# Expert tiles of neighbouring pairs interleaved, with split residual gathers and a later finish

**Trace summary.** One profiled execution on the slowest core, in us unless ns is written; L12 is line 12 of the kernel. 1 busy time (PEld: TensorE's weight loads), 2 busy tenths in 40 slices (PEclk: granted clock), 3 DMA queues, 4 the chain that ended last, 5 costly groups with the idle time before them and its releaser, 6 DMA issues.

```text
span 3342.9 us, 73661 instructions; the slowest of 8 cores (3261.2 to 3342.9 us)
## 1 busy us (share of the span) xinstructions
PE 2691.3 (81%) x27780; PEld 1412.3 (42%) x27780; DVE 1494.1 (45%) x2494; ACT 1345.6 (40%) x2639; POOL 884.8 (26%) x1101
## 2 busy tenths in 40 slices
PE   2878989989998967756998999877770878888886
PEld 2424444444444445534444455443440433334433
DVE  5324555565556654434344333232336344344444
ACT  5424555555555544433222222232220344344444
POOL 0111222241243442211000011000002455555655
PEclk9988999999999978876999999988885888999999
DMA  8676657666656558894797398489993568777664
GB/s 240 122 123 106 120 96 124 118 99 127 118 108 113 102 102 133 130 202 83 183 218 229 58 112 120 147 152 197 190 210 101 214 239 281 262 251 244 248 243 159
DMA packets 153673, 536.80 MB, mean 161 GB/s; under 512 B 39504, under 2 KB 56656, under 8 KB 127216
## 3 DMA queue, kind: packets, MB, share of 16 engines
q0 software_dynamic: 85744, 346.52, 50.0%
q1 hardware_dynamic: 62976, 152.01, 17.0%
q10 hardware_dynamic: 4608, 33.56, 3.0%
HBM read 710.06 MB, written 293.08 MB: 300 GB/s over the span
## 4 chain that ended last, share of the span: by engine, by line
PE 54%; DMA 19%; issue 11%; DVE 8%; ACT 4%; POOL 3%; SPq 2%; DVEq 0%; ACTq 0%; POOLq 0%
PE bk L471 54%; DMA h_s<-big 5%; DMA big<-h_s 4%; DMA big<-h_s,big 3%; DMA rkv_s<-big 2%; DMA big<-w_kv 2%; SPq L2415 2%; DVE big L1788 1%; POOL big L2225 1%; DVE big L2006 1%; DMA big<-w_out 1%; DMA big<-x 1%; ACT big L1229 1%; POOL big L2233 1%; DVE big L1706 0%
## 5 line engine op out<-in xcount | busy, mean ns | idle before, releaser
L471 PE MATMUL bk<-big 64*64 64x64 bf16 (+8 forms) x27524 | 2659.3, 270 | 625.5 <-issue 82.6
L471 PEld LDWEIGHTS bk<-big 64*64 64x64 bf16 (+5 forms) x27524 | 1380.0, 111 | 1900.7 <-issue 1073.2
L1558 DVE TENSOR_TENSOR big<-bk,big 128x256 bf16<-128x256 f32 x256 | 108.0, 422 | 289.8 <-PE bk L471 289.5
L1643 DVE TENSOR_TENSOR big<-bk,big 128x512 f32<-128x512 f32 x128 | 85.2, 688 | 339.7 <-PE bk L471 280.5
L1229 ACT ACTIVATE big<-big 128x512 bf16<-128x512 f32 x128 | 80.5, 629 | 385.9 <-DVE big L1643 382.3
L2006 DVE TENSOR_TENSOR big<-big 128x2048 f32<-128x2048 f32 x48 | 110.0, 2294 | 156.6 <-DMA big<-h_s,big 154.8
L1363 ACT ACTIVATE big<-bk 128x512 bf16<-128x512 f32 x96 | 57.1, 595 | 298.8 <-PE bk L471 296.0
L1160 ACT ACTIVATE big<-bk 128x512 bf16<-128x512 f32 x192 | 114.2, 595 | 130.0 <-PE bk L471 127.1
L2012 DVE SCALAR_TENSOR_TENSOR big<-big 128x2048 f32<-128x2048 f32 x48 | 112.8, 2351 | 104.1 <-POOL big L2254 100.0
L1382 ACT ACTIVATE big<-bk,big 128x512 f32<-128x512 f32 x192 | 131.8, 689 | 56.9 <-PE bk L471 56.0
L1468 DVE SCALAR_TENSOR_TENSOR big<-bk,big 128x512 f32<-128x512 f32 (+1 forms) x108 | 80.7, 747 | 155.8 <-ACT big L1055 89.0
(11 more groups left out here) (166 smaller groups left out, 2474.1 us busy)
## 6 DMA issues: line engine op xcount, KB each, us to landing
big<-x SPq DMA_DIRECT2D x32, 1024.0 KB, 8.4
wgb<-wg_l POOLq DMA_DIRECT2D x64, 512.0 KB, 14.1
wub<-wu_l POOLq DMA_DIRECT2D x64, 512.0 KB, 12.0
wdb<-wd_l POOLq DMA_DIRECT2D x64, 512.0 KB, 12.2
h_s<-big ACTq DMA_DIRECT2D x32, 1024.0 KB, 15.7
rkv_s<-big SPq DMA_DIRECT2D x96, 256.0 KB, 7.2
big<-rkv_s SPq DMA_DIRECT2D x96, 256.0 KB, 8.1
big<-w_in POOLq DMA_DIRECT2D x34, 512.0 KB, 9.5
```

The lines of the kernel that those rows point to most:

```text
L471: return pe.e.matmul(o, lhsT=lhsT, rhs=rhs, start=start, stop=stop)
L1558: dve.e.tensor_tensor(out=Wn[:, :, 64:128], in0=r3(bank("p_lb", i, n)[:, 0:256], 4), in1=Wc[:, :, 64:128], op=ALU.add).then_inc(*tick("wp" ...
L1643: dve.e.tensor_tensor(out=hb[tt % 3][:, ds_], in0=bank("p_pj", st, tt, db), in1=hb[tt % 3][:, ds_], op=ALU.add).then_inc(*tick("hadd", st, ...
```

**Timings so far.**

- time, median of 3 executions: 3342.91 us (3312.82 to 3534.54)
- profiled execution, its time: 3344.88 us
- its span (slowest core, core 4): 3342.9 us; other cores 3261.2 to 3320.3 us
- mean granted TensorE clock, core 4: 0.909
- busy: PE, DVE, ACT, POOL: 2691.3, 1494.1, 1345.6, 884.8 us
- DMA: 536.80 MB, mean 161 GB/s

**Task.**

```python
def _hier_moe(hn, ...):                 # 16 experts, D = 2048, MOE_FF = 512
    ...                                  # top-1 group of 4, then top-2 experts inside it
    out = jnp.zeros_like(t)
    for e in range(MOE_EXPERTS):
        hid = jax.nn.silu(t @ w_gate[e]) * (t @ w_up[e])
        out = out + gates[:, e:e + 1] * (hid @ w_down[e])
    return out.reshape(B, S, D)

h = h + _hier_moe(rmsnorm(h, norm_ffn_g), ...)
return rmsnorm(h, norm_final_g)
```

**Patch.** The 48 tiles are walked in another order, a fixed list in which the last tile of a pair comes after the next pair has begun, and weight loads follow from that list. The token rank by which the first and second expert of a token are told apart follows the new order (a constant row of turn numbers). The residual is gathered twice for each tile into different buffers: rows of first experts from `h2_s`, summed and stored to `h1_s`, and rows of second experts from `h1_s`, summed, normed and stored to `out`. Square, root, final product and store of a tile come 3 or 4 steps after its products, the two sums 2 and 3 steps after.

```diff
@@ -20,7 +20,16 @@
 WORDS = 51200
 NPAIR = 16
 NTILE = 3 * NPAIR
-NCST = 1280
+NCST = 1344
+TILES = [(0, 0), (0, 1), (1, 0), (0, 2), (1, 1)]
+for _j in range(2, NPAIR, 2):
+    TILES += [(_j, 0), (_j, 1), (_j - 1, 2), (_j, 2), (_j + 1, 0), (_j + 1, 1)]
+TILES += [(NPAIR - 1, 2)]
+assert len(TILES) == len(set(TILES)) == NTILE
+COLUMN = [2 * j + k if k < 2 else 2 * NPAIR + j for j, k in TILES]
+LOADS = {}
+for _t, (_j, _k) in enumerate(TILES):
+    LOADS.setdefault((_j, _k // 2), max([-1] + [t for t in range(_t) if TILES[t][0] % 2 == _j % 2]))
 
 LORA = [(4096, 128), (4224, 128), (4352, 32)]
 PLAN = [("lora", 0), ("lora", 1), ("lora", 2)] + [("rkv", b) for b in (8, 0, 16)]
...
@@ -433,13 +444,14 @@
         wsets = [[ald.bf16(8192) for _ in range(3)] for _ in range(2)]
         xsls = [alg8.bf16(D) for _ in range(2)] + [ald.bf16(D) for _ in range(3)]
         NXS = len(xsls)
-        sbs = [alg8.bf16(512) for _ in range(2)]
-        hids = [alg8.bf16(512) for _ in range(2)]
-        hTs = [r3(alt.bf16(512), 4) for _ in range(2)]
-        XTs = [r3(alt.bf16(D), 16) for _ in range(2)]
-        yos = [alt.f32(D) for _ in range(3)]
-        hrs = [alt.f32(D) for _ in range(3)]
-        junk3 = alt.bf16(D)
+        sbs = [mc8[:, i * 256:(i + 1) * 256].bitcast(BF16) for i in range(2)]
+        hids = [big[:, i * 256:(i + 1) * 256].bitcast(BF16) for i in range(2)]
+        hTs = [r3(big[:, 512:768].bitcast(BF16), 4), r3(alt.bf16(512), 4)]
+        XTs = [r3(alg8.bf16(D), 16), r3(alt.bf16(D), 16)]
+        yos = [alt.f32(D) for _ in range(2)]
+        has = [alt.f32(D) for _ in range(2)]
+        hbs = [alt.f32(D) for _ in range(3)]
+        junks = [y[:, 0:D // 2].bitcast(BF16) for y in yos]
 
         def unit(u):
             hp, q = divmod(u, NQ)
@@ -461,8 +473,7 @@
             return (gi * 8 + tq * 2 + db) % 2
 
         def trow(t):
-            j, k = divmod(t, 3)
-            return 2 * j + k if k < 2 else 32 + j
+            return COLUMN[t]
 
         RW_END = [("gn6", NU - 1), ("sn", 4 * NI - 1), ("p_y", 4 * NI - 1), ("s32", 4 * NI - 1), ("p_g", NU - 1), ("GL", NU - 1), ("vpev", 31, 1)]
 
@@ -956,7 +967,7 @@
             m.then_inc(*tick("p_xt", t, q4))
 
         def pe_product(t, m_):
-            j, k = divmod(t, 3)
+            j, k = TILES[t]
             kind, back = (("p_gg", "silu"), ("p_uu", "hid"))[m_]
             w = r3(wsets[j % 2][m_], 16)
             pb, was = take("all", (kind, t), (back, t))
...
@@ -1375,43 +1386,40 @@
             act.e.activation(out=hTs[t % 2], in_=r3(bank("p_ht", t), 4), func=AF.Copy).then_inc(*tick("hta", t))
 
         def act_gated(t):
-            if t >= 3:
-                act.wait_ge(*at("ost", t - 3))
+            if t >= 2:
+                act.wait_ge(*at("hsb", t - 2))
+                act.wait_ge(*at("hsq", t - 2))
             for db in range(4):
                 act.wait_ge(*at("p_yy", t, db))
-                act.e.activation(out=yos[t % 3][:, db * 512:(db + 1) * 512], in_=bank("p_yy", t, db), func=AF.Copy,
+                act.e.activation(out=yos[t % 2][:, db * 512:(db + 1) * 512], in_=bank("p_yy", t, db), func=AF.Copy,
                                  scale=gat[:, trow(t):trow(t) + 1]).then_inc(*tick("ya", t, db))
 
         def act_square(t):
-            act.wait_ge(*at("hsum", t))
+            act.wait_ge(*at("hsb", t))
             if t > 0:
                 act.wait_ge(*at("hsq", t - 1))
             if t >= 3:
                 act.wait_ge(*at("hout", t - 3))
-            act.e.activation(out=junk3, in_=hrs[t % 3], func=AF.Square, scale=float(D ** -0.5), accum_out=hst_[t % 3][:, 0:1]).then_inc(*tick("hsq", t))
+            act.e.activation(out=junks[t % 2], in_=hbs[t % 3], func=AF.Square, scale=float(D ** -0.5), accum_out=hst_[t % 3][:, 0:1]).then_inc(*tick("hsq", t))
 
         def act_experts():
             act.wait_ge(*at("decoded"))
             act.wait_ge(*at("p_inv"))
             for q4 in (1, 3):
                 act_xt(0, q4)
-            for t in range(NTILE + 1):
-                k = t % 3
-                if k != 1 and t >= 3:
-                    act_square(t - 3)
+            for t in range(NTILE + 3):
                 if t + 1 < NTILE:
                     act_xt(t + 1, 1)
                 if t < NTILE:
                     act_silu(t)
-                if t > 0:
+                if 0 < t <= NTILE:
                     act_turned(t - 1)
-                if k == 0 and t >= 3:
-                    act_square(t - 2)
+                if t >= 3:
+                    act_square(t - 3)
                 if t + 1 < NTILE:
                     act_xt(t + 1, 3)
-                if t > 0:
+                if 0 < t <= NTILE:
                     act_gated(t - 1)
-            act_square(NTILE - 1)
 
         def scalar_program():
             act.wait_ge(*at("consts", 7))
@@ -1956,10 +1964,8 @@
             tt_(lo32, lo32, pos12, ALU.add)
             tt_(step[:, :, 0:48], step[:, :, 0:48], step[:, :, 1:49], ALU.subtract)
             mark("step")
-            ts_(late32, hi32, 32.5, ALU.is_gt)
-            ts_(key32, hi32, -63.5, ALU.add)
-            tt_(key32, key32, late32, ALU.mult)
-            tt_(key32, key32, hi32, ALU.add)
+            tt_(turned, step[:, :, 0:48], turns.unsqueeze(1).to_broadcast([128, 32, 48]), ALU.mult)
+            red_(key32, turned)
             tt_(late32[:, 0:16], key32[:, 0:16], key32[:, 16:32], ALU.is_gt)
             ts_(late32[:, 16:32], late32[:, 0:16], -1.0, ALU.mult, 1.0, ALU.add)
             for c2 in range(2):
@@ -2000,39 +2006,38 @@
                 dve.wait_ge(*at("p_ht", t - 2))
             dve.e.tensor_tensor(out=hids[t % 2], in0=bank("p_uu", t), in1=sbs[t % 2], op=ALU.mult).then_inc(*tick("hid", t))
 
-        def dve_sum(t):
+        def dve_first(t):
             dve.wait_ge(*at("ya", t, 3))
-            dve.wait_ge(*at("hg", t))
-            dve.e.tensor_tensor(out=hrs[t % 3], in0=yos[t % 3], in1=hrs[t % 3], op=ALU.add).then_inc(*tick("hsum", t))
+            dve.wait_ge(*at("ha", t))
+            dve.e.tensor_tensor(out=has[t % 2], in0=yos[t % 2], in1=has[t % 2], op=ALU.add).then_inc(*tick("hsa", t))
+
+        def dve_last(t):
+            dve.wait_ge(*at("ya", t, 3))
+            dve.wait_ge(*at("hb", t))
+            dve.e.tensor_tensor(out=hbs[t % 3], in0=yos[t % 2], in1=hbs[t % 3], op=ALU.add).then_inc(*tick("hsb", t))
 
         def dve_out(t):
             st = hst_[t % 3]
             dve.wait_ge(*at("hroot", t))
             dve.wait_ge(*at("gain", 2))
-            dve.e.scalar_tensor_tensor(out=yos[t % 3], in0=hrs[t % 3], scalar=st[:, 2:3], in1=gBt, op0=ALU.mult, op1=ALU.mult).then_inc(*tick("hout", t))
+            dve.e.scalar_tensor_tensor(out=hbs[t % 3], in0=hbs[t % 3], scalar=st[:, 2:3], in1=gBt, op0=ALU.mult, op1=ALU.mult).then_inc(*tick("hout", t))
 
         def dve_experts():
             for q4 in (0, 2):
                 dve_xt(0, q4)
-            for t in range(NTILE + 1):
-                k = t % 3
+            for t in range(NTILE + 3):
+                if 2 <= t < NTILE + 2:
+                    dve_first(t - 2)
                 if t + 1 < NTILE:
                     dve_xt(t + 1, 0)
-                if k != 1 and t >= 3:
-                    dve_out(t - 3)
+                if t >= 3:
+                    dve_last(t - 3)
                 if t + 1 < NTILE:
                     dve_xt(t + 1, 2)
                 if t < NTILE:
                     dve_hid(t)
-                if k == 0 and t >= 3:
-                    dve_out(t - 2)
-                elif k == 1 and t >= 3:
-                    dve_sum(t - 2)
-                elif k == 2:
-                    dve_sum(t - 2)
-                    dve_sum(t - 1)
-            dve_sum(NTILE - 1)
-            dve_out(NTILE - 1)
+                if t >= 3:
+                    dve_out(t - 3)
 
         def vector_program():
             dve_start()
@@ -2218,8 +2223,8 @@
 
             def weights(j, b, ms):
                 for m in ms:
-                    c = 16 * b + j
-                    t = 3 * j + 1 if b else 3 * (j - 2) + 2
+                    c = NPAIR * b + j
+                    t = LOADS[j, b]
                     if t >= 0:
                         pool.wait_ge(*(at("p_gg", t) if m == 0 else at("p_uu", t) if m == 1 else at("p_yy", t, 3)))
                     pool.e.indirect_dma_start(out=wsets[j % 2][m], out_offset=None, in_=wbf[m], in_offset=bass.IndirectOffsetOnAxis(ap=widx[:, c:c + 1], axis=0),
@@ -2233,18 +2238,27 @@
                     pool.e.indirect_dma_start(out=xsls[t % NXS], out_offset=None, in_=hn_s, in_offset=bass.IndirectOffsetOnAxis(ap=tidx[:, c:c + 1], axis=0),
                                               bounds_check=rows_max, oob_is_err=False).then_inc(*land("xl", t, slot=t % NXS))
 
-            def residual(t):
+            def first_residual(t):
                 c = trow(t)
+                if t >= 2:
+                    pool.wait_ge(*at("hf", t - 2))
```

(93 more changed lines are left out.)

**Outcome.** New time over old: 1.023, so slower.

The changed kernel takes 3401.05 us, median of 4 executions (3381.93 to 3415.61), against 3327.86 us for the kernel before on the same chip: a ratio of 1.023, 95% interval 1.0186 to 1.0274. It is slower; whether by more than 2% the interval leaves open. The profiled execution took 3400.32 us, its slowest core 3398.7 us; the median cores of the two dies took 3377.7 and 3377.8 us at clocks of 0.910 and 0.908. In the kernel before they had 0.913 on both dies, so the clock is not what changed.

What follows compares the result with a forecast made beforehand. PE was taken to set the pace only between waits: 102 us of waits removed, less 25 for POOL's new loop, 12 for the tail and 3 for the ranking, gives 62 us, from 3343 to 3281 us, range 3235 to 3345.

Steps and rivals of the forecast that it cites:

- DVE and POOL are busy 42 and 55%, so neither fills: Expert part: an added sum of 2.29 us on DVE and issue of 1.40 us on POOL a tile fill neither engine.
- A new loop of store, landing and gather, 13.6 us a tile: On POOL, first-row store, its landing and the waiting gather take 13.6 us against PE's 12.6 busy, giving back 25 us.
- Most of 73.8 + 28.2 = 102 us of PE's waits go: PE, expert part: waits of 73.8 us for turned hidden rows and 28.2 us for up weights mostly go away.
- The ranking costs about 3 us: Ranking, where PE idled 79.2 us before: the change makes it about 3 us longer.
- The way to the other side: POOL's loop: store landings grow to some 13 us under steadier DMA load, loop 15.8 us a tile, time about 3385 us.

**Why the prediction was wrong.**

**The outcome and its main cause.** 3281 us and a gain were forecast; the kernel got slower, 3401 us against 3328, ratio 1.023. The main cause is POOL's serial pass over a tile. The root of a tile's square sum, computed on POOL, releases the final product on DVE, the store that waits for that product stood at the head of POOL's next pass, and the next root at its end, so that the wait for the product and all of POOL's issues add up to one ring of 15.9 us a tile, where the kernel before went at 14.3 us a tile on its median core (16.0 in the changed kernel, long passes included). Moving only that store further back in the pass took the ring to 13.2 us and the ratio from 1.023 to 1.0047. Adding two 0.57 us instructions to POOL's pass lengthened the ring by 1.0 us and cost 30 to 50 us. By the sums of POOL's own rows (gathers, scatters, weight loads, roots, over the expert part) its busy time rose from 415.5 to 498.3 us and its idle time fell from 395.5 to 373.1, together by 60.4 us, and the span of the profiled core rose by 55.8.

**"DVE and POOL are busy 42 and 55%, so neither fills."** This is the step that failed: the prediction took the added sum and gather as free, because both engines were idle nearly half of the time or more, and it followed one loop of POOL's waits, not POOL's whole program through one pass. A busy share says nothing of an engine that waits in program order inside a ring. POOL was busy 60% in the changed kernel, and its normal pass had hardly any slack. The 82.8 us of added busy time were also more than the 1.4 us an issue that the prediction counted (48 x 1.4 = 67, measured 56.1 for the new gather itself): output stores and weight loads were stretched, by 41.4 and 37.4 us, because they now ran beside DVE's two sums, while roots and first-row stores lost 32.0 and 17.3 us of such stretches. With the first sum cut to 64 columns the weight issues fell from 1.9 to between 1.04 and 1.13 us. Of the 93 issues that began while one of DVE's two sums ran, 92 ended 0.86 to 0.92 us after the sum. The Trainium skill, on the page "SBUF — State Buffer", section "SBUF: two separate sides", says that VectorE and GpSimd share a port pair under an exclusive lock, which a VectorE instruction with two SBUF inputs takes against a GpSimd instruction that reads SBUF, so that the other fully blocks. The trace agrees in that such issues outlast the sum, with 2.29 and 2.49 us for issues of 1.0 us.

**"A new loop of store, landing and gather, 13.6 us a tile."** The wrong loop: the prediction gave the pace of the changed kernel to a store of first rows, its landing and the gather that waits for it. The landings did shorten, from 10.8 to 7.0 us, and POOL's waits for them fell from 115.8 to 35.1 us. With those waits taken away (three buffers for the first gather, and the second one reading the old residual without waiting) the kernel took 3421 and 3432 us, no less than with them. That loop was never the general pace; POOL's ring, at 15.9 us, was slower.

**"Most of 73.8 + 28.2 = 102 us of PE's waits go."** The wait for the turned hidden rows did go, as the square stands behind them. But PE's idle time rose by 54 us all the same, from 212.5 to 267.0, as the copies of the next tile's rows, on ACT and DVE, now stand behind work that waits for POOL (58.3 and 41.4 us of PE's waits). The larger lead of weight loads brought nothing: PE's waits for up, gate and down weights, from 2600 us to the end, were 28.2 + 8.6 + 5.6 = 42 us before and 26.6 + 24.3 + 11.0 = 62 us after. With the old order in the changed kernel the gate weights alone cost 87.7 us on PE and the ratio was 1.0172 (1.0094 to 1.0249), no clear difference from the 1.023 with the new: the new order trades those waits for six passes of 21 to 24 us on the profiled core, the one looked at behind two passes with the DMA engines at 0.98 and 0.99.

**"The ranking costs about 3 us."** It cost 7.3 us of PE's wait (79.2 to 86.5), a small miss.

**The way to the other side.** The prediction's strongest way to a loss was that landings of stores grow to 13 us, which makes its loop 15.8 us and the time 3385 us. That time and that loop came near the 3401 and 15.9 us measured by luck: the landings were 7.0 us.

**What stays open.** With the store moved, the kernel is still not faster than the one before (1.0013 to 1.0081). The trace of that kernel names two candidates for the rest: the stretched issues, and about 99 us of waits for landings at the first gather, mostly in six long passes. How much of the time each is worth was not settled: with the store moved and those waits taken away too, the ratio was 1.0109 (1.0038 to 1.0181). The moved store with the old order of the tiles, in which no long pass appeared, was not run.

**What to carry to other kernels.**

Before moving work between engines, write down the ring through every in-order engine: what one pass waits for, what it releases, and where in the pass each stands. Where that ring sets the pace, a wait at the head of a pass for something that the end of the last pass released costs its full latency in every pass, however low the engine's busy share; put the store of a finished tile where its input has long been ready. And when DVE gets more two-input work, count the issues on POOL that will run beside it.

**What the runs showed of the hardware.**

In the changed kernel an indirect gather or scatter of 128 rows cost POOL 1.0 us of issue and 0.3 us to the next, and mostly 1.9 to 2.5 us where it began beside a 2.29 us DVE sum of two on-chip operands; it then ended about 0.9 us after the sum. With the first sum cut to 64 columns, a store that began 0.17 us after the other sum (2871.61 against 2871.44) took 3.03 us. Moving a store in the program only moved the stretch: with the output store later in the pass its mean fell from 1915 to 1018 ns, and that of the gather for rows of second experts rose from 1170 to 2028. From the end of DVE's product to the start of the POOL store that waited for it went 0.82 us (2873.40 to 2874.22; 0.79 to 0.84 us in 45 of 48 tiles), over seven times the 0.11 us from the root's end on POOL to DVE's start (2870.94 to 2871.05). It was the same with the first sum cut short, so it is not that sum which holds the store.
